# Latent attention: probabilities normalised in place by ScalarE ahead of their transposes

## The edit

ScalarE multiplies a unit's probabilities in place by the inverse of their row sums, and the transposes wait for that. The products of ones with the diagonal, the diagonals of GpSimd and their semaphore go; VectorE inverts the sums unit by unit, and copies the output instead of multiplying it. ScalarE copies the transposes of a unit one step later, and TensorE makes the values one step later.

```diff
             mx, nmx = sb("mla_mx", [P, 4]), sb("mla_nmx", [P, 4])
-            rs, rinv, diag = sb("mla_rs", [P, 2, 4]), sb("mla_rinv", [P, 4]), sb("mla_diag", [P, 2, 2, P])
-            over = sb("mla_over", [P, 1, P])
+            rs, rinv = sb("mla_rs", [P, 4]), sb("mla_rinv", [P, 4])
             bank = ps("mla_bank", [P, 8, 512])
...
             s_done, mx_done, exp_done = sem("mla_s"), sem("mla_mx"), sem("mla_exp")
-            t_done, t_ev, rinv_done, diag_done = sem("mla_t"), sem("mla_t_ev"), sem("mla_rinv"), sem("mla_diag")
+            t_done, t_ev, rinv_done, p_done = sem("mla_t"), sem("mla_t_ev"), sem("mla_rinv"), sem("mla_p")
             pv_done, o_done = sem("mla_pv"), sem("mla_o")
...
                     sp.dma_start(sel[:, :], A["sel"]).then_inc(dec_w_in, 16)
-
-                @block.gpsimd
-                def _(pool):
-                    with pool.Fori(0, 4) as gi:
-                        for pr in range(NPAIR):
-                            big = pr % 2
-                            pool.wait_ge(rinv_done, gi * NPAIR + (pr + 1))
-                            nc.gpsimd.tensor_tensor(diag[:, big], ident[:, :].unsqueeze(1).broadcast_to((P, 2, P)),
-                                                    rinv[:, 2 * big:2 * big + 2].unsqueeze(2).broadcast_to((P, 2, P)),
-                                                    ALU.mult).then_inc(diag_done, 1)
 
...
                             qd, big, hh, qb, h = unit(u)
-                            pe.wait_ge(exp_done, gi * UNITS + (u + 2))
+                            pe.wait_ge(p_done, gi * UNITS + (u + 1))
                             for b, b0, nb in batches(u):
...
                                 for hh in range(2):
-                                    MM(bank[hh * DV:(hh + 1) * DV, 7, big * 256:big * 256 + P],
+                                    m = MM(bank[hh * DV:(hh + 1) * DV, 7, big * 256:big * 256 + P],
                                        vg[:, kb, (h - 1 + hh) * DV:(h + hh) * DV], probT[big][:, qd % 2, hh, kb, :],
                                        start=kb == 0, stop=kb == qb)
-                            pe.wait_ge(diag_done, gi * NPAIR + (pr + 1))
-                            for hh in range(2):
-                                m = MM(bank[hh * DV:(hh + 1) * DV, 7, big * 256 + P:big * 256 + 2 * P], ones[:, 0:DV],
-                                       diag[:, big, hh, :], start=True, stop=True)
                             m.then_inc(pv_done, 1)
...
                         pe.wait_ge(dve_ev, gi * 5 + 5)
-                        for u in range(UNITS + 1):
+                        for u in range(UNITS + 2):
                             if u + 2 < UNITS:
...
                                 turn(u)
-                            if u >= 3 and u % 4 in (3, 0):
-                                values((u - 3) // 4 * 2 + (u % 4 == 0))
+                            if u >= 4 and u % 4 in (0, 1):
+                                values((u - 4) // 4 * 2 + u % 4)
 
...
                                                  bias=nmx[:, u % 4:u % 4 + 1],
-                                                 accum_out=rs[:, qd % 2, 2 * big + hh:2 * big + hh + 1]).then_inc(exp_done, 1)
+                                                 accum_out=rs[:, u % 4:u % 4 + 1]).then_inc(exp_done, 1)
+
+                        def normalise(u):
+                            qd, big, hh, qb, _ = unit(u)
+                            act.wait_ge(rinv_done, gi * UNITS + (u + 1))
+                            row = prob[big][:, hh, 0:(qb + 1) * P]
+                            nc.scalar.mul(row, row, rinv[:, u % 4:u % 4 + 1]).then_inc(p_done, 1)
 
...
                                 exponential(u + 1)
-                            turned(u)
+                            normalise(u)
+                            if u:
+                                turned(u - 1)
+                        turned(UNITS - 1)
 
...
                     n0 = ch.n
-                    PER = 2 + 2 * UNITS + NPAIR
+                    PER = 2 + 2 * UNITS
                     with dve.Fori(0, 4) as gi:
...
 
-                        def inverse(pr):
-                            big = pr % 2
-                            dve.wait_ge(exp_done, gi * UNITS + (last_of(pr) + 2))
-                            V.reciprocal(rinv[:, 2 * big:2 * big + 2],
-                                         rs[:, pr // 2 % 2, 2 * big:2 * big + 2]).then_inc(rinv_done, 1)
+                        def inverse(u):
+                            dve.wait_ge(exp_done, gi * UNITS + (u + 2))
+                            V.reciprocal(rinv[:, u % 4:u % 4 + 1], rs[:, u % 4:u % 4 + 1]).then_inc(rinv_done, 1)
 
...
                             dve.wait_ge(pv_done, gi * NPAIR + (pr + 1))
-                            ch.link(V.tensor_copy(over[:, 0, :], bank[:, 7, big * 256 + P:big * 256 + 2 * P]))
-                            V.tensor_tensor(mixa[:, bass.ds(gi * 2 + qd // 4, 1), qb * P:(qb + 1) * P],
-                                            bank[:, 7:8, big * 256:big * 256 + P], over[:, :, :], ALU.mult).then_inc(o_done, 1)
+                            V.tensor_copy(mixa[:, bass.ds(gi * 2 + qd // 4, 1), qb * P:(qb + 1) * P],
+                                          bank[:, 7:8, big * 256:big * 256 + P]).then_inc(o_done, 1)
 
...
                         maximum(1)
-                        for u in range(UNITS + 2):
-                            if u >= 4 and u % 4 in (0, 1):
-                                outputs((u - 4) // 4 * 2 + u % 4)
+                        inverse(0)
+                        for u in range(UNITS + 3):
+                            if u >= 5 and u % 4 in (1, 2):
+                                outputs((u - 5) // 4 * 2 + u % 4 - 1)
                             if u + 2 < UNITS:
                                 maximum(u + 2)
-                            if u < UNITS and u % 4 >= 2:
-                                inverse(u // 4 * 2 + u % 4 - 2)
+                            if u + 1 < UNITS:
+                                inverse(u + 1)
                         assert ch.local == PER, ch.local
...
```

## The computation

```python
def block(args):
    i, qn_b, qr_b = args
    s = (jnp.einsum('nqhd,nshd->nhqs', qn_b, k_nope)
         + jnp.einsum('nqhr,nsr->nhqs', qr_b, k_rope)).astype(jnp.float32) * MLA_SCALE
    qpos = i * Q_BLOCK + jnp.arange(Q_BLOCK)
    s = jnp.where(kpos[None, :] <= qpos[:, None], s, NEG)
    p = jax.nn.softmax(s, axis=-1).astype(v.dtype)
    return jnp.einsum('nhqs,nshd->nqhd', p, v)
```

## The kernel as it stood

| what | us |
| --- | --- |
| time, median of 3 runs | 3272.31 (3272.3 to 3274.55) |
| profiled execution, own time | 3271.06 |
| its span in the profile | 3269.3 |
| TensorE busy | 3021.2 (92%) |
| VectorE busy | 1754.2 (54%) |
| ScalarE busy | 715.4 (22%) |
| GpSimd busy | 919.8 (28%) |
| one stretch of the attention loop, 565 to 645 (80.00 us) | TensorE 76.02, VectorE 48.06, ScalarE 46.46, GpSimd 9.79 |

### One profiled run, no edit

The page is one execution under the profiler, slowest core; times in us unless marked ns, Lnnn a source line. Parts: engine busy times, 40 slices in busy tenths (PEclk is TensorE's granted clock), DMA queues, the critical chain, the costliest instruction groups (busy, mean ns, idle before and its releaser), DMA issues. The chain is left out here.

```text
span 3269.3 us, 58624 instructions
## 1 busy us (share of the span) xinstructions
PE 3021.2 (92%) x22071; PEld 2709.9 (83%) x22071; DVE 1754.2 (54%) x2759; ACT 715.4 (22%) x1511; POOL 919.8 (28%) x560
## 2 busy tenths in 40 slices
PE   6867999998888879999999999997889999999996
PEld 6844666667666679999999999994589999999996
DVE  8794655564555543652534435657837525435254
ACT  3111544552333311210000001104613100000001
POOL 3200000101111124433444343430034444333432
PEclk9988999998999979999999999998989999999998
DMA  2100000004766621111111111212111111111112
GB/s 99 53 14 31 15 14 14 0 26 133 202 199 192 200 82 45 58 42 55 45 42 49 40 56 37 69 33 73 52 52 59 44 48 45 42 55 35 55 39 73
DMA packets 129107, 205.64 MB, mean 63 GB/s; under 512 B 14833, under 2 KB 95729, under 8 KB 128274
## 3 DMA queue, kind: packets, MB, share of 16 engines
q1 hardware_dynamic: 127858, 200.07, 20.2%
q10 hardware_dynamic: 1152, 4.23, 0.3%
HBM read 189.87 MB, written 6.25 MB: 60 GB/s over the span
## 5 line engine op out<-in xcount | busy, mean ns | idle before, releaser
L137 PE MATMUL ps_trunk_out<-sb_h_hi,sb_slab_hi 128*128 128x344 f32 x2400 | 768.8, 320 | 0.0
L138 PE MATMUL ps_trunk_out<-sb_h_hi,sb_slab_lo 128*128 128x344 f32 x2400 | 765.5, 319 | 0.0
L139 PE MATMUL ps_trunk_out<-sb_h_lo,sb_slab_hi 128*128 128x344 f32 x2400 | 765.4, 319 | 0.0
L121 POOL TENSOR_TENSOR sb_slab_hi<-sb_slab_raw,sb_ones 128x1024 fp32r<-128x1024 f32 (+3 forms) x214 | 344.7, 1611 | 1366.7 <-PE ps_trunk_out L139 1051.5
L123 POOL TENSOR_TENSOR sb_slab_lo<-sb_slab_raw,sb_slab_hi 128x1024 fp32r<-128x1024 f32 (+3 forms) x214 | 489.2, 2286 | 16.8
L137 PEld LDWEIGHTS ps_trunk_out<-sb_h_hi,sb_slab_hi 128*128 128x128 f32 x2400 | 450.8, 188 | 0.6
L138 PEld LDWEIGHTS ps_trunk_out<-sb_h_hi,sb_slab_lo 128*128 128x128 f32 x2400 | 450.7, 188 | 0.6
L139 PEld LDWEIGHTS ps_trunk_out<-sb_h_lo,sb_slab_hi 128*128 128x128 f32 x2400 | 450.7, 188 | 0.0
L137 PE MATMUL ps_trunk_out<-sb_ffn_a_hi,sb_slab_hi 128*128 128x344 f32 x1056 | 337.3, 319 | 4.9 <-DVEq L1589 4.9
L139 PE MATMUL ps_trunk_out<-sb_ffn_a_lo,sb_slab_hi 128*128 128x344 f32 x1056 | 338.3, 320 | 0.0
L138 PE MATMUL ps_trunk_out<-sb_ffn_a_hi,sb_slab_lo 128*128 128x344 f32 x1056 | 336.5, 319 | 0.0
(11 more groups left out here) (401 smaller groups left out, 5150.8 us busy)
## 6 DMA issues: line engine op xcount, KB each, us to landing
sb_dec_ck<-cache SPq DMA_DIRECT2D x512, 144.0 KB, 2.4
sb_slab_raw<-f_w_gu SPq DMA_DIRECT2D x88, 512.0 KB, 3.6
sb_slab_raw<-f_w_down SPq DMA_DIRECT2D x32, 384.0 KB, 3.1
sb_slab_raw<-f_w_down SPq DMA_DIRECT2D x32, 320.0 KB, 2.9
sb_slab_raw<-e_w_out SPq DMA_DIRECT2D x24, 256.0 KB, 2.6
sb_slab_raw<-o_w_in SPq DMA_DIRECT2D x12, 512.0 KB, 3.6
sb_slab_raw<-e_w_in SPq DMA_DIRECT2D x10, 512.0 KB, 3.4
sb_x_first<-x SPq DMA_DIRECT2D x8, 516.0 KB, 8.5
```

The source lines that it names most:

```text
L121: nc.gpsimd.tensor_tensor(hi, raw, one, ALU.mult).then_inc(self.hi_done[s], 1)
L137: nc.tensor.matmul(out[:, t, 0:TT], a, x_hi(k)[:, cols], start=k == 0, stop=False)
L138: nc.tensor.matmul(out[:, t, 0:TT], b, x_hi(k)[:, cols], start=False, stop=False)
L139: last = nc.tensor.matmul(out[:, t, 0:TT], a, x_lo(k)[:, cols], start=False, stop=k == kc - 1)
```

## Expected

TensorE's pace of 9.46 us per turn in the attention loop was to give way to a ring of 11.1 us, 1.6 us more. Over some 30 steady turns that adds 49 us: 3321 us, range 3298 to 3345 us.

## On the chip

Slower: a run takes 4.0% more time than it did.

| | before | after |
| --- | --- | --- |
| time, median of 4 runs (us) | 3273.43 (3272.3 to 3278.74) | 3407.73 (3401.17 to 3409.73) |
| ratio | | 1.0399 (95% interval 1.0384 to 1.0414) |
| span of the profiled execution (us) | 3269.3 | 3406.1 |
| start of the decode part's cache transposes, just behind the attention (us) | 774.0 | 905.2 |

What follows compares the result with a forecast made beforehand.

Steps and rivals of the forecast that it cites:

- The ring: Attention loop: scores, maximum, exp, normalise and transposes of the unit before, next scores close over two units; two make 11.1 us.
- turn: One pass of the attention loop over four units, two small and two large; 9.46 us before, 32 in the loop.
- ScalarE not the limit: In the attention loop, ScalarE's work stays below the ring, at an estimated 8 to 9 us per turn.
- The length of the ring: Attention loop, large u: 4.45 us until ScalarE is free, 0.36 small pass, 0.39 small transposes, 0.1 handover: 5.3 us.
- the handover: Term in the ring beside the small pass and the small transposes, estimated at 0.1 us.
- One turn for all: Attention loop: 11.1 us against 9.46, so 1.6 us more per turn, for some 30 of 32 turns: +49 us.
- the sizes of the forecast: Unit sizes in the attention loop that the ring was summed for: large 896 columns, small 256, as in turns 2 and 6.
- The clock: TensorE in the attention loop: the forecast had no term for a fall of its granted clock.

## Looking back

### Why the prediction was right in direction and wrong in size

The forecast was slower, 3321 us (+49), with a range up to 3345; the kernel took 3407.73 us (+134). The main cause is the order and not the work: ScalarE's new pass over unit u (its product with the inverse row sums), and the copies of the transposes that were moved behind it, stand behind the exponential of unit u+1, and TensorE issues the scores of u+2 only behind the transposes that wait for both. That ring over two units is longer than TensorE's work, and in the gaps that it leaves TensorE's clock falls to half. With the pass made but its result put aside, so that the transposes do not wait for it, and with the copies ahead of it, the kernel took 3262.49 us, 14 us less than before.

Two steps of the forecast failed most. The ring was summed without the copies of the transposes, with 0.1 us where 0.63 were measured; and TensorE's clock was put at nothing, which cost at least 41 us.

- **The ring, right.** The prediction said that scores, maximum, exponential, the pass over the unit before, its transposes and the next scores close over two units and that this, and not the number of matmuls, sets the turn. Making the scores of the large units one step earlier, with nothing else changed, took the time from 3407.73 to 3320.2 us.
- **ScalarE not the limit, right.** It was put below the ring, at 8 to 9 us per turn. With the pass's result put aside and the copies ahead of it ScalarE was busy for 63.88 of 71.00 us, 8.0 us per turn, and the turns from the second on took 8.2 to 9.9 us.
- **The length of the ring, too short.** The small transposes were put 4.91 us behind the start of the scores (4.45 up to the pass, 0.36 for it, 0.1 for the handover). In a ring with the same sizes they started after 5.38 us: the pass started after 4.36 us, the copies of the large transposes 0.39 us later, and the small transposes 0.63 us after that, where the sum had 0.1. So what was missing is the copy that stands between the pass and the next transposes. That it belongs in the ring was shown by two runs: with the wait for the pass alone taken away the kernel took 3385.63 us, only 22 less, and with the copies then moved ahead of the pass 3262.49 us.
- **One turn for all.** The sum set two rings, 11.1 us together, against one turn of 9.46 us and took the difference, 1.6 us, for every turn. With unused matmuls in the gaps of TensorE to hold its clock up, two steps of the ring at the sizes of the forecast took 11.87 us together. Over the first seven turns of a pass that kernel took 11.80 us on average and the kernel before 9.03: 2.8 us more per turn. The whole kernel took 3366.74 us, so about 92 us of the loss remain when the clock is held up, where 49 were forecast.
- **The clock, not in the sum at all.** The sum priced TensorE's waits as lost time only. Behind a wait of 3.07 us the granted clock was 0.50 (1.2 GHz) for 5.9 us, and the scores of one large unit took 3.78 us where they take 1.98 at full clock. With the unused matmuls in the gaps the granted clock of the first pass's loop rose from 0.88 to 1.00 (in the other passes from 0.87 to 0.97 or 0.98) and the time fell by 41 us, although TensorE had more to do. Those 41 us are a lower bound, since the fill does not hold the clock up everywhere.

The Trainium skill has a price for the pass: "ScalarE: Activation LUTs", under "What ACT_TABLE_LOAD costs", states about 280 ns plus 0.833 ns a column for an ACTIVATE with one pointer operand, and 186 ns plus the same where scale and bias are immediate. For 256 columns that is an estimate of 0.49 us for the pass, and of 0.40 for a copy if a copy costs what an ACTIVATE with immediates does. The trace agrees on the pass, which took 0.49 us; the copies of 256 columns took a little less, 0.36 to 0.38. This price would not have mended the forecast: the copies start 0.39 us behind the start of the pass, close to the 0.36 that the sum had.

### What to carry to other kernels

When a step is put between two engines, write down the ring: follow each engine's list and each shared buffer from a piece of work back to its successor, and add every instruction that stands ahead in the same list, the copies that free a buffer too. Compare the ring with the pace of the limiting engine for every size that the loop takes, not for one. Where the ring was longer here, gaps on TensorE cost more than their length, and issuing the scores one step earlier was worth more than the instructions saved: it gave back 87.5 of 134 us, where the kernel with the ring open was 14 us faster than before.

### What the runs showed of the hardware that was not expected

The fall of the clock did not need a long standstill. The windows view of the change, microsecond by microsecond in turn 2:

```profile
365.00:366.00 1.00, 0.17 (x1) 0.00 (x0) 0.86 (x4) 0.90 (x1) 0.00 (x0) 1.00 0.00 0
366.00:367.00 1.00, 0.00 (x0) 0.00 (x0) 0.32 (x2) 1.00 (x5) 0.00 (x0) 0.90 0.00 0
367.00:368.00 1.00, 0.87 (x4) 0.54 (x6) 0.00 (x0) 1.00 (x5) 0.00 (x0) 0.50 0.00 0
...
372.00:373.00 1.00, 1.00 (x6) 0.82 (x4) 0.97 (x2) 0.00 (x0) 0.00 (x0) 0.50 0.00 0
373.00:374.00 1.00, 1.00 (x14) 0.85 (x14) 0.41 (x3) 0.59 (x1) 0.00 (x0) 0.68 0.00 0
374.00:375.00 1.00, 1.00 (x24) 1.00 (x20) 0.00 (x0) 1.00 (x4) 0.00 (x0) 1.00 0.00 0
```

TensorE was idle for 1.96 us here (365.17 to 367.13), and the granted clock was at 0.50 for about the next 6 us, in which the engine was busy nearly all of the time, before it came back.

The unused matmuls, each into the same PSUM columns as the one ahead of it, cost 0.12 us per instruction (3.71 us for 32, 2.83 for 24) at a granted clock of 1.00, while the values of the same shape took 0.07 (1.09 us for 16). Why is not shown by any run.
